# Running the u projection of a gated MLP branch inside the second attention pass of a two-layer trunk

## The diff under test

The gated MLP's u projection becomes generators of one step. Those of slabs u0 and u1 stand between the second-half attention items, the first item ahead of them and the last behind them; those of u2 and u3 follow the last attention item in the same pipeline. Their PSUM tiles come from the six buffers of ring `psB` and no longer from all eight. The slots of u0 and u1 are given back only after the last q projection has given back q2 and q3, which keeps the plan's order.

```diff
             if nxt is not None:
-                next(nxt)
-                keep.append(nxt)
+                try:
+                    next(nxt)
+                    keep.append(nxt)
+                except StopIteration:
+                    pass
...
             tm_proj(b, [sl_a, sl_b], p)
             if lastj:
                 W.done(2)
+                if j == 1:
+                    ust["q1done"] = True
+                    W.done(ust["pend"])
+                    ust["pend"] = 0
             yield
...
+        ust = {"q1done": False, "pend": 0}
+        uslabs = {}
+
+        def u_item(j, oc, ti, firstj, lastj):
+            if firstj:
+                uslabs[j] = W.get()
+            sl = uslabs[j]
+            wvv = wv(sl, 0, 16, 256)
+            g = j * 2 + oc
+            off, n = tt[ti]
+            p = psB.next()
+            for c in range(NCH):
+                S.op("pe", "matmul", reads=cbb(HT + c, off, n) + [b_wsl[sl]], writes=[b_ps[p]], inc=(c == NCH - 1),
+                     out=psum[p][:, 0:n], lhsT=wvv[:, c, oc * 128:(oc + 1) * 128], rhs=cbv(HT + c, off, n),
+                     start=(c == 0), stop=(c == NCH - 1))
+            gelu_tanh(None, psum[p][:, 0:n], [b_ps[p]], cbv(GT + g, off, n), cbb(GT + g, off, n), n)
+            if lastj:
+                if ust["q1done"]:
+                    W.done(1)
+                else:
+                    ust["pend"] += 1
+            return
+            yield
+
+        def u_items(js):
+            res = []
+            for j in js:
+                grp = [(oc, ti) for oc in range(2) for ti in range(len(tt))]
+                for idx, (oc, ti) in enumerate(grp):
+                    res.append(u_item(j, oc, ti, idx == 0, idx == len(grp) - 1))
+            return res
+
         items = [kv_item(b, b == kvblocks[-1]) for b in kvblocks]
-        for j in range(2):
-            items += [attn_item(j, b, b == F[0], b == F[-1]) for b in F]
+        items += [attn_item(0, b, b == F[0], b == F[-1]) for b in F]
+        a1 = [attn_item(1, b, b == F[0], b == F[-1]) for b in F]
+        u01, u23 = u_items([0, 1]), u_items([2, 3])
+        mixed = [a1[0]]
+        ui = 0
+        for it_ in a1[1:]:
+            per = -(-len(u01) // (len(a1) - 1))
+            mixed += u01[ui:ui + per]
+            ui += per
+            mixed.append(it_)
+        mixed += u01[ui:]
+        items += mixed + u23
         run_pipeline(items)
...
-        for j in range(4):
-            sl = W.get()
-            wvv = wv(sl, 0, 16, 256)
-            for oc in range(2):
-                g = j * 2 + oc
-                for (off, n) in tt:
-                    p = psr.next()
-                    for c in range(NCH):
-                        S.op("pe", "matmul", reads=cbb(HT + c, off, n) + [b_wsl[sl]], writes=[b_ps[p]], inc=(c == NCH - 1),
-                             out=psum[p][:, 0:n], lhsT=wvv[:, c, oc * 128:(oc + 1) * 128], rhs=cbv(HT + c, off, n),
-                             start=(c == 0), stop=(c == NCH - 1))
-                    gelu_tanh(None, psum[p][:, 0:n], [b_ps[p]], cbv(GT + g, off, n), cbb(GT + g, off, n), n)
-            W.done(1)
```

## What the kernel has to compute

```python
for l in range(DEPTH):                                   # 2 layers, x: (4, 2048, 2048) f32
    h = rms_norm(x, mix_norm[l])
    proj = h @ w_in[l]                                   # q 1024 | k 256 | v 256 | u, v of SGU 2 x 1024 | gates 2 x 2048
    q, k, v, uv, gate_logits = jnp.split(proj, cuts, axis=-1)
    q = apply_rope(rms_norm(q.reshape(B, S, 16, 64), q_norm[l]), cos, sin)
    k = apply_rope(rms_norm(k.reshape(B, S, 4, 64), k_norm[l]), cos, sin)
    v = v.reshape(B, S, 4, 64)
    branch_a = sliding_window_attention(q, k, v, sinks[l]) @ w_attn_branch[l]      # window 128
    branch_b = chunked_sgu(jax.nn.gelu(uv), w_spatial[l], b_spatial[l],            # u * (tril(W) vn + b)
                           sgu_ln_g[l], sgu_ln_b[l]) @ w_sgu_branch[l]
    gates = jax.nn.sigmoid(gate_logits)
    merged = gates[..., :2048] * branch_a + gates[..., 2048:] * branch_b
    x = x + merged @ w_out[l]
    h2 = rms_norm(x, ffn_norm[l])
    x = x + (jax.nn.silu(h2 @ w_gate[l]) * (h2 @ w_up[l])) @ w_down[l]             # D_FF 5632
```

## The kernel as it stood

| | |
|---|---|
| timed, median of two | 4722.4 us (4678.98 and 4765.81) |
| profiled execution, its own time | 4378.52 us |
| its span, slowest core | 4376.6 us (all cores 4311.9 to 4376.6) |
| TensorE matmul busy | 3799.8 us, 87% |
| VectorE / ScalarE busy | 1122.3 us, 26% / 677.5 us, 15% |
| granted TensorE clock, mean | 0.931 |
| weight queue, share of 16 DMA engines | 89.9%, 470.19 MB |
| chain that ended last | PE 62%, DMA 22%, DVE 8%, issue 4%, ACT 3% |

### Its profile

One profiled execution on the slowest core, in us unless ns is written; L12 is line 12 of the kernel. 1 busy time (PEld: TensorE's weight loads), 2 busy tenths in 40 slices (PEclk: granted clock), 3 DMA queues, 4 the chain that ended last, 5 costly groups with the idle time before them and its releaser, 6 DMA issues.

```text
span 4376.6 us, 55053 instructions; the slowest of 8 cores (4311.9 to 4376.6 us)
## 1 busy us (share of the span) xinstructions
PE 3799.8 (87%) x21093; PEld 2084.5 (48%) x21325; DVE 1122.3 (26%) x2191; ACT 677.5 (15%) x1263; POOL 556.1 (13%) x525
## 2 busy tenths in 40 slices
PE   4788999999988789999977878899998878988998
PEld 2565666777765434344434533344444533333444
DVE  3632222211254311111125421211114431111112
ACT  2431102000023200100003410100002420010000
POOL 0001110111110111111110011111111011111111
PEclk8988998999999899999987889999999988999999
DMA  5356997999986699999994679999998679999999
GB/s 115 50 73 82 112 125 87 120 124 119 123 105 78 91 116 132 115 141 139 141 159 80 83 93 114 121 137 137 141 140 110 78 97 114 126 110 134 130 137 141
DMA packets 939919, 499.69 MB, mean 114 GB/s; under 512 B 10568, under 2 KB 932872, under 8 KB 939664
## 3 DMA queue, kind: packets, MB, share of 16 engines
q0 software_dynamic: 925968, 470.19, 89.9%
q1 hardware_dynamic: 13696, 25.97, 1.9%
HBM read 957.89 MB, written 8.39 MB: 221 GB/s over the span
## 4 chain that ended last, share of the span: by engine, by line
PE 62%; DMA 22%; DVE 8%; issue 4%; ACT 3%; DVEq 0%; SPq 0%; ACTq 0%; POOLq 0%
PE ps L100 57%; DMA sb_wsl<-w_up 7%; PE ps L94 5%; DMA sb_wsl<-w_attn 4%; DMA sb_wsl<-w_sgu 4%; DVE sb_tm L94 3%; DVE sb_cb L94 2%; DMA sb_wsl<-w_out 2%; DMA sb_wsl<-w_down 2%; DVE sb_sm L94 1%; ACT L94 1%; DMA sb_xin<-x 1%; DMA out<-sb_xin 1%; ACT sb_sm L94 1%; DMA sb_xin<-w_spatial 1%
## 5 line engine op out<-in xcount | busy, mean ns | idle before, releaser
L100 PE MATMUL ps<-sb_cb,sb_wsl 128*128 128x512 bf16 (+1 forms) x14919 | 3053.4, 355 | 254.3 <-DMA sb_wsl<-w_sgu 112.2
L100 PEld LDWEIGHTS ps<-sb_cb,sb_wsl 128*128 128x128 bf16 x15120 | 1496.4, 99 | 1648.9 <-issue 420.0
L94 ACT ACTIVATE sb_tm<-ps 128x512 f32<-128x512 f32 (+2 forms) x467 | 250.4, 536 | 2665.9 <-PE ps L94 2665.4
L94 DVE TENSOR_TENSOR sb_cb<-ps,sb_tm 128x512 bf16<-128x512 f32 (+1 forms) x300 | 183.5, 612 | 1717.7 <-PE ps L94 1250.8
L94 PE MATMUL ps<-sb_cb,sb_wsl 128*128 128x512 bf16 (+1 forms) x1200 | 423.6, 353 | 1.4
L94 DVE TENSOR_TENSOR sb_xT<-ps,sb_xT 128x512 f32<-128x512 f32 (+1 forms) x400 | 244.6, 612 | 681.4 <-PE ps L94 681.4
L100 PE MATMUL ps<-sb_wsl,sb_cb 128*128 128x256 bf16 x2666 | 360.3, 299 | 13.7 <-DVE sb_cb L94 13.7
L100 PEld LDWEIGHTS ps<-sb_wsl,sb_cb 128*128 128x128 bf16 x2666 | 279.9, 107 | 81.7 <-issue 25.4
L115 POOL DMA_DIRECT2D sb_wsl<-w_in x120 | 137.3, 1147 | 970.8 <-PE ps L94 957.6
L115 POOL DMA_DIRECT2D sb_wsl<-w_gate x88 | 100.4, 1141 | 920.4 <-PE ps L94 912.2
L115 POOL DMA_DIRECT2D sb_wsl<-w_down x128 | 124.8, 975 | 669.7 <-PE ps L94 660.3
(11 more groups left out here) (93 smaller groups left out, 1362.3 us busy)
## 6 DMA issues: line engine op xcount, KB each, us to landing
sb_wsl<-w_in POOLq DMA_DIRECT2D x120, 1024.0 KB, 12.7
sb_wsl<-w_gate POOLq DMA_DIRECT2D x88, 1024.0 KB, 12.5
sb_wsl<-w_up POOLq DMA_DIRECT2D x88, 1024.0 KB, 16.4
sb_wsl<-w_down POOLq DMA_DIRECT2D x96, 768.0 KB, 12.6
sb_wsl<-w_out POOLq DMA_DIRECT2D x32, 1024.0 KB, 17.6
sb_wsl<-w_attn POOLq DMA_DIRECT2D x32, 512.0 KB, 7.8
sb_wsl<-w_sgu POOLq DMA_DIRECT2D x32, 512.0 KB, 5.8
sb_wsl<-w_down POOLq DMA_DIRECT2D x32, 512.0 KB, 7.8
```

Of the source, the lines that this page charges most:

```text
L94: self.q[eng].append(lambda e, meth=meth, kw=kw, h=h: getattr(e, meth)(**kw).then_inc(h, 1))
L100: self.q[eng].append(lambda e, meth=meth, kw=kw: getattr(e, meth)(**kw))
```

## On the chip

Run time went up by 1.8%.

The changed kernel is slower. The ratio of the compared executions (4401.8 to 4441.8 us for the changed kernel) is 1.018, with a 95% interval of 1.0105 to 1.0256. The medians over all executions, 4597.73 us for the changed kernel and 4667.48 us for the kernel before, point the other way only because they mix in executions in which the cores of a die ran at a lower granted clock (down to 0.79 instead of 0.93), with either kernel. The profiled execution took 4420.52 us beside 4378.52 us before. As a mean over its eight cores the span grew by 48 us, from 4347.8 to 4396.1 us.

What follows compares the result with a forecast made beforehand. TensorE was the nearest limit, but not alone, with most of the saving going to the weight stream: about 4 us per layer, 16 us in all. The time was put at the earlier runs' level, 4706 us, between 4645 and 4775.

Steps and rivals of the forecast that it cites:

- likeliest case: Second q pass to first v projection: about 4 us won per layer, 16 us in all, 0.4%; 0.82 for within 2%.
- bad case: Table loads delay every round 3 us more, u2's wait lowers the clock: 25 us lost per layer, 4822 us; slower 0.08.
- bound of 72 us: At most 4.7 us saved in the pass, 11 in the drain, 3 of low clock in u: 18 per layer.
- The step that failed: Second q pass with two u slabs: 27.2 + 13.8 us of matmul and 6 us of waits, from 1322 to near 1369.
- The next step: After the pass, v1 lands 2 + 4 x 7.9 us later, near 1403; first v projection complete near 1404.5.
- case to the other side: Table loads add 3 us per round, the wait for u2 lowers the clock: four layers lose 25 us each; slower 0.08.
- level of 4706 us: Whole kernel: time put at the level of the timed runs before, 4679 and 4766 us; range 4645 to 4775.

## Afterwards

### Why the prediction was wrong

The prediction was no change, 0.4% faster, with the time at 4706 us. The comparison gave 1.8% slower (1.05% to 2.56%). The stretches in which the second attention pass, the u projection and the v pass run grew by 58 us over four passes through a layer (589.5 to 647.6 us as means over the cores), and the whole span by 48 us as a mean over the cores, so the rest of the kernel lost nothing in sum. The main cause is the interleaving itself, u groups between attention items: with the same u groups all behind the last q projection the stretches took 573.0 us. It costs in three ways, which together come to more than 58 us, because filled gaps give some back:

- **Table reloads, about 22 us.** With the u projection in its own loop ScalarE loads the gelu tables once per layer. With one u group between two attention items it loads them for most groups and then loads Exp's again, at 1.28 us each: 126 loads instead of 84 on every core. TensorE then waits for Exp: by the program the matmuls of probabilities times V need its output, and the last transposes need a PSUM tile of the ring that Exp reads from. With Copy in place of the gelu of u the loads were 84 again and 22 us came back. The prediction's likeliest case held this cost only inside 6 us of waits a pass, with 3 us more a round kept for its bad case. The Trainium skill, page "ScalarE: Activation LUTs", section "Table sets: the hidden batching unit", has the rule "Batch activation calls by **set**, not by function", and this trace agrees: 42 loads more, 22 us.
- **Late slabs, about 20 us.** u2 and u3 take the slots of the last q slabs, in both kernels, and so are issued only when the second attention pass has done its last q projection: now 57.2 us after u0, before 31.8 us. v0 and v1, for which the slots of u0 and u1 are held, go out with them. Before, u2 was wanted 36 us after its issue; now it is wanted 4.9 us after it. TensorE waits some 4.8 us for u2 in a layer of four blocks and 9.5 us in the first layer, of five blocks (24 us in all on core 0), and runs the next 14 matmuls in 4.84 us instead of 3.18. With u2 and u3 cut to an eighth of their bytes, 20 us came back. The prediction saw this wait, put it in the right place, and had u2's landing right: 10 us after the issue, measured 9.7. Its likeliest case put what the wait does to the clock at nothing; only its bad case named it.
- **Attention items thinned out, 30 to 35 us as an estimate, and by it the largest.** Each u group takes a round of the pipeline to itself, so while they last only one round in three brings a new attention item. A round with one u group is 3.4 us of matmul, and in the layer of five blocks, where a group has 320 columns, 2.2 us. The chain of head norm and rotary on ScalarE and VectorE between an item's projection and its transposes takes about 7 us (ScalarE starts at 1364.82, the transposes at 1371.82). Before, a round was 8.2 us and covered it. Now TensorE waits 3.2 us behind that chain, and the following group of 15 matmuls takes 5.9 us instead of 3.4; in the layer of five blocks it waits three times for 4.2 to 4.4 us. The waits of this kind went from 13.1 to 33.0 us in all on core 0. With both costs above taken out the stretch was still 13.4 us over before, and all of that was in the layer of five blocks (16.2 us there, -1.5 to 0.3 us in each of the other three): in the others the filled gaps pay for the thinned rounds, in this one they do not. With the 16.5 us that u in the drain alone gains (below) added, it is 30 us. Two runs with light slabs, one with u groups in rounds of their own and one with them in the rounds of the attention items, took 627.9 and 593.0 us, 35 us apart. They ran on different chips, so the size is an estimate; no run isolates this cost with everything else as it stands.

Against these stands what the prediction counted as the gain: u fills the drain, the stretch in which the last attention items finish. That part was right in kind: with all u groups behind the last q projection and none between attention items, the stretches were 16.5 us shorter than before (573.0 against 589.5 us), and the kernel took 4343.4 and 4344.9 us beside 4361.6 to 4382.0 us. That kernel takes its PSUM tiles for u from the same six buffers, so the smaller ring does not by itself make the change a loss. The prediction's bound of 72 us was much too wide for the gain; on core 0, TensorE still waits 24.6 us for the copy of the transposed queries and 11.4 us for Exp in these windows.

The step that failed is the length of the second attention pass with u0 and u1 in it. The prediction took the matmuls, 27.2 + 13.8 us, and an estimate of 6 us of waits: 47 us. Measured were 57.2 us in that layer on core 0, 46.9 us of matmuls and 10.3 us of stops. The error is in adding engine times as if the rounds kept their overlap. Part of the 10 us is only attention work that moved forward out of the drain, which is why the part behind the pass, 57.7 us instead of 73.8 less 13.8, is 2.3 us shorter; the balance of the layer is 9.3 us lost where 4 us were to be won. That layer was then taken four times. It is the mildest of the four: up to the middle of the v pass they lost 23.8, 10.8, 13.1 and 11.5 us as means over the cores, most of all the layer of five blocks, whose second attention pass went from 41.1 to 87.0 us. The first v projection was through 93.8 us after the end of the first q pass (1332.66 to 1426.42), not 82.5 us; before it was 85.7 us (1322.06 to 1407.81).

The next step let the landing of the fourth slab, v1, 33.6 us after the issue, set the end of the first v projection. Its time held nearly (the projection was complete 36.6 us after the issue), its reason did not: TensorE did not wait for v0 or v1 here, so its own work, waits and clock set it. In kind, what happened is the prediction's case to the other side, table loads in the rounds and a lower clock behind the wait for u2, at 58 us instead of the 100 us that it gave; the thinned rounds stood in neither case.

The theory that I brought to the experiments fell in part as well. I held that rounds without an attention item were the main trouble, so that letting u0 and u1 ride in the rounds of the attention items would save 50 to 70 us of pass. That variant was 1.4% slower than before (1.0099 to 1.0185). It removed the wait behind head norm and took 27 us off the second pass, but bought a wait of 6.3 us for u0, wanted 6.3 us after its issue, and the part behind the pass grew by 29 us. With all four u slabs made light it was level with before (593.0 against 589.5 us). So the thinned rounds are a real cost, but taking them away pays only when the slabs are there. The level of 4706 us was taken from the two timed executions of before, and the median of the changed kernel came out at 4597.73 us, under the range of 4645 to 4775 us. That miss is one of level: the executions spread from 4401.75 to 4835.29 us, and the profiled one before, at 4378.52 us, had already shown that two values did not span it.

### What to carry to other kernels

Filling the gaps of a software pipeline with matmuls is only free if the filler keeps the table set of the activations around it, finds its weights already there, and does not push the pipeline's own items further apart than the latency of their chains. Before moving work forward in a ring of slots, write down when each slot is given back and when its next slab is wanted: a pass that grows longer issues the slabs behind it later, and a slab used earlier may be wanted before it lands. An estimate made on one layer holds for the others only if they have the same shapes. The part of the move that costs least of this (here the filler behind the last item, in the drain) can be taken alone, and was the only one that gained.

### What the runs showed of the hardware

A stop of TensorE of a few us can cost more than its length. After waits of 4.84, 5.33 and 6.27 us behind a transfer, and after a stretch with waits of 3.21 and 1.04 us, the next 14 or 15 matmuls of 512 columns took 4.84 to 5.90 us instead of 3.18 to 3.40 us, at a granted clock of 0.58 to 0.66, that is in part at 1.2 and not 2.4 GHz. A stop of 1.50 us behind Exp (until 1414.83) did not: the next 15 took 3.40 us at 1.00. With the u groups in the rounds of the attention items, making the u slabs light took away 37.0 us of waits and 11.8 us of busy time with them. The Trainium skill, page "TensorE: Matmul & The Clock Gate", section "HAM oscillation — how this bites in real kernels", describes the same pattern of a transfer wait that leaves the next tile cold; the granted clock here agrees, with 0.86 to 0.91 in the windows of the changed kernel against 0.92 before.

A table load held ScalarE for its 1.28 us and hardly more: the load that began at 1404.70 was followed by the gelu at 1405.99, and the next load, at 1407.51, by Exp at 1408.80. It was not done ahead of need: the one at 1404.70 came after ScalarE had waited 8.51 us for the matmuls whose result the gelu reads.
